# Two best experts by pair counts, the sort of the experts ahead of the gathered rows, the gates' part behind them

## What was changed

The two best experts of a row are no longer found by two rounds of maximum, comparison and tie-break. For each pair of the eight logits it is counted how many experts stand ahead of one (greater, or equal with a lower number), and chosen is a count under 1.5. The old two rounds (two_best) are still computed, for the gates alone, later. The sort (turns) comes directly behind the first picks, ahead of turned_rows; its second half, which turns gates, marks and ranks into the visiting order, becomes a function of its own (turn_columns) and runs behind the gates.

```diff
@@ -336,7 +336,7 @@
     lg, eq, key, oh1, oh2, lg2 = (per_expert() for _ in range(6))
     GATE_AT = cut[0]
     gate, marks, rank = (per_expert() for _ in range(3))
-    chosen = lg
+    chosen = lg2
     gcol = small[:, col(KD):cut[0]]
     psc = small[:, col(2):cut[0]]
     m1, m2, kk, gap, e2, g1, g2 = (small[:, col(TT):cut[0]] for _ in range(7))
@@ -1577,6 +1577,12 @@
                     unit(DCH - 1, t, 0, more=False)
                 low_aT(DU - 1, 1)
 
+            def rows_of_8(a):
+                return a.unsqueeze(1).broadcast_to([P, EXPERTS, EXPERTS])
+
+            def columns_of_8(a):
+                return a.unsqueeze(2).broadcast_to([P, EXPERTS, EXPERTS])
+
             def over_e(a):
                 return a.unsqueeze(2).broadcast_to([P, TT, EXPERTS])
 
@@ -1587,7 +1593,7 @@
                     drain(V_.tensor_copy(hT_route[:, 4:8, t * P:(t + 1) * P], bank_k(1, f"fT{t}1")), 1, f"fT{t}1")
                     link(inverse((1, "o"), "x", t))
 
-                revb = rev.unsqueeze(1).broadcast_to([P, TT, EXPERTS])
+                link(V_.tensor_tensor(by_turn[:, :, :], columns_of_8(turn_no), rows_of_8(turn_no), ALU.is_gt))
                 wait_full(dve, 1, "logits")
                 for t in range(TT):
                     ins = V_.tensor_scalar(lg[:, t, :], jb(1, "logits")[:, t * EXPERTS:(t + 1) * EXPERTS], rs["x", t], None,
@@ -1595,19 +1601,20 @@
                 drain(ins, 1, "logits")
                 wait_drained(dve, 1, "logits")
 
-                def top(src, m, oh):
-
-                    link(V_.tensor_reduce(m, src, AX.X, ALU.max))
-                    link(V_.tensor_tensor(eq, src, over_e(m), ALU.is_equal))
-                    link(V_.tensor_tensor(key, eq, revb, ALU.mult))
-                    link(V_.tensor_reduce(kk, key, AX.X, ALU.max))
-                    link(V_.tensor_tensor(oh, key, over_e(kk), ALU.is_equal))
-
-                top(lg, m1, oh1)
-                link(V_.scalar_tensor_tensor(lg2, oh1, NEG, lg, ALU.mult, ALU.add))
-                top(lg2, m2, oh2)
-                V_.tensor_tensor(chosen, oh1, oh2, ALU.add).then_inc(chosen_ready, 1)
-                V_.tensor_tensor(gap, m2, m1, ALU.subtract).then_inc(gap_ready, 1)
+                for t in range(TT):
+                    V_.tensor_tensor(products[:, t, :, :], rows_of_8(lg[:, t, :]), columns_of_8(lg[:, t, :]), ALU.is_gt)
+                    last = V_.tensor_tensor(products[:, TT + t, :, :], rows_of_8(lg[:, t, :]), columns_of_8(lg[:, t, :]), ALU.is_equal)
+                link(last)
+                for t in range(TT):
+                    last = V_.tensor_tensor(products[:, TT + t, :, :], products[:, TT + t, :, :], by_turn[:, :, :], ALU.mult)
+                link(last)
+                link(V_.tensor_tensor(products[:, 0:TT, :, :].rearrange("p t e f -> p (t e f)"),
+                                      products[:, 0:TT, :, :].rearrange("p t e f -> p (t e f)"),
+                                      products[:, TT:2 * TT, :, :].rearrange("p t e f -> p (t e f)"), ALU.add))
+                link(V_.tensor_reduce(eq.rearrange("p t e -> p (t e)"), products[:, 0:TT, :, :].rearrange("p t e f -> p (t e) f"),
+                                      AX.X, ALU.add))
+                V_.tensor_scalar(chosen.rearrange("p t e -> p (t e)"), eq.rearrange("p t e -> p (t e)"), 1.5, None, ALU.is_lt)\
+                    .then_inc(chosen_ready, 1)
                 dve.wait_ge(chosen_ready, 1)
                 for t in range(TT):
                     last = V_.tensor_scalar(marks[:, t, :], chosen[:, t, :], rs["x", t], None, ALU.mult)
@@ -1618,6 +1625,23 @@
                 drain(V_.tensor_copy(count, rk[:, TT * EXPERTS:(TT + 1) * EXPERTS]), 1, "ranks")
                 wait_drained(dve, 1, "ranks")
 
+            def two_best():
+
+                revb = rev.unsqueeze(1).broadcast_to([P, TT, EXPERTS])
+
+                def top(src, m, oh):
+
+                    link(V_.tensor_reduce(m, src, AX.X, ALU.max))
+                    link(V_.tensor_tensor(eq, src, over_e(m), ALU.is_equal))
+                    link(V_.tensor_tensor(key, eq, revb, ALU.mult))
+                    link(V_.tensor_reduce(kk, key, AX.X, ALU.max))
+                    link(V_.tensor_tensor(oh, key, over_e(kk), ALU.is_equal))
+
+                top(lg, m1, oh1)
+                link(V_.scalar_tensor_tensor(lg2, oh1, NEG, lg, ALU.mult, ALU.add))
+                top(lg2, m2, oh2)
+                V_.tensor_tensor(gap, m2, m1, ALU.subtract).then_inc(gap_ready, 1)
+
             def gates():
 
                 dve.wait_ge(e2_ready, 1)
@@ -1630,23 +1654,20 @@
 
             def turns():
 
-                def rows(a):
-                    return a.unsqueeze(1).broadcast_to([P, EXPERTS, EXPERTS])
-
-                def columns(a):
-                    return a.unsqueeze(2).broadcast_to([P, EXPERTS, EXPERTS])
-
                 link(V_.scalar_tensor_tensor(key_no, count, float(EXPERTS), tie, ALU.mult, ALU.add))
-                link(V_.tensor_tensor(by_pair[:, :, :], rows(key_no), columns(key_no), ALU.is_gt))
+                link(V_.tensor_tensor(by_pair[:, :, :], rows_of_8(key_no), columns_of_8(key_no), ALU.is_gt))
                 link(V_.tensor_reduce(turn, by_pair[:, :, :], AX.X, ALU.add))
-                link(V_.tensor_tensor(by_turn[:, :, :], rows(turn), columns(turn_no), ALU.is_equal))
-                link(V_.tensor_tensor(by_pair[:, :, :], by_turn[:, :, :], rows(rev), ALU.mult))
+                link(V_.tensor_tensor(by_turn[:, :, :], rows_of_8(turn), columns_of_8(turn_no), ALU.is_equal))
+                link(V_.tensor_tensor(by_pair[:, :, :], by_turn[:, :, :], rows_of_8(rev), ALU.mult))
                 link(V_.tensor_reduce(order, by_pair[:, :, :], AX.X, ALU.add))
                 link(V_.tensor_scalar(order, order, -1.0, float(EXPERTS), ALU.mult, ALU.add))
                 V_.tensor_copy(order_int, order).then_inc(order_ready, 1)
+
+            def turn_columns():
+
                 columns6 = small[:, GATE_AT:GATE_AT + 3 * TT * EXPERTS].rearrange("p (a e) -> p a e", e=EXPERTS)
                 for a in range(3 * TT):
-                    last = V_.tensor_tensor(products[:, a, :, :], by_turn[:, :, :], rows(columns6[:, a, :]), ALU.mult)
+                    last = V_.tensor_tensor(products[:, a, :, :], by_turn[:, :, :], rows_of_8(columns6[:, a, :]), ALU.mult)
                 link(last)
                 link(V_.tensor_reduce(turned_columns[:, :, :].rearrange("p a r -> p (a r)"),
                                       products[:, :, :, :].rearrange("p a r e -> p (a r) e"), AX.X, ALU.add))
@@ -1791,9 +1812,11 @@
             attention(1)
             route()
             picks([0], rank, marks, [0])
+            turns()
+            turned_rows([0])
+            two_best()
             gates()
-            turned_rows([0])
-            turns()
+            turn_columns()
             for of, c in ITEMS:
                 if (of, c) == (LAST, 0):
                     dve.wait_ge(routed, 1)
```

More of the change, by code:

```diff
@@ L1596, in route @@
                 wait_drained(dve, 1, "logits")
+                for t in range(TT):
[12 more added lines that the diff above has]
+                    .then_inc(chosen_ready, 1)
+                dve.wait_ge(chosen_ready, 1)
+                for t in range(TT):
+                    last = V_.tensor_scalar(marks[:, t, :], chosen[:, t, :], rs["x", t], None, ALU.mult)
+                link(last)
+                wait_full(dve, 1, "ranks")
+                rk = jb(1, "ranks")
+                V_.tensor_copy(rank, rk[:, 0:TT * EXPERTS].rearrange("p (t e) -> p t e", t=TT))
+                drain(V_.tensor_copy(count, rk[:, TT * EXPERTS:(TT + 1) * EXPERTS]), 1, "ranks")
+                wait_drained(dve, 1, "ranks")
+            def two_best():
+                revb = rev.unsqueeze(1).broadcast_to([P, TT, EXPERTS])
                 def top(src, m, oh):
```

## The program it belongs to

```python
def moe_swiglu(h, w_router, w_gate, w_up, w_down):
    logits = jnp.einsum('bsd,de->bse', h, w_router).astype(jnp.float32)
    top_val, top_idx = lax.top_k(logits, TOP_K)          # TOP_K = 2 of 8
    gates = jax.nn.softmax(top_val, axis=-1)
    combine = jnp.sum(jax.nn.one_hot(top_idx, N_EXPERTS, dtype=jnp.float32) * gates[..., None], axis=-2)
    out = jnp.zeros_like(h)
    for e in range(N_EXPERTS):                           # w_gate, w_up: 1024 x 3584, w_down: 3584 x 1024 each
        out = out + combine[..., e:e + 1] * swiglu(h, w_gate[e], w_up[e], w_down[e])
    return out
```

## The kernel as it stood

| | us, unless marked |
|---|---|
| median of 3 runs (lowest to highest) | 1231.77 (1231.27 to 1233.06) |
| profiled execution, its own time | 1233.44 |
| its span | 1231.3 |
| TensorE busy | 1193.1 (97%) |
| VectorE busy | 317.7 (26%) |
| ScalarE busy | 261.0 (21%) |
| TensorE waiting for down weights in the ring, 440 us on | 2.9 (3 times) |
| second gathering by TensorE starts at | 437.97 |
| HBM read | 416.92 MB |
| DMA rate from 600 to 700 us | 419 GB/s |
| DMA rate from 405 to 410 us | 16 GB/s |

### Its profile

How to read it: one execution, slowest core, us unless ns; L and a number is a source line. 1 busy time by engine, 2 the same in 40 slices (tenths; PEclk the granted TensorE clock), 3 DMA queues, 4 the chain that set the end, 5 groups by cost and what they waited for, 6 DMA issues and landing times. The chain is left out here.

```text
span 1231.3 us, 17277 instructions
## 1 busy us (share of the span) xinstructions
PE 1193.1 (97%) x7182; PEld 631.1 (51%) x7182; DVE 317.7 (26%) x550; ACT 261.0 (21%) x443; POOL 22.9 (2%) x48
## 2 busy tenths in 40 slices
PE   9999999998998999999999999999999989999996
PEld 6977888886887443334334333334333323433332
DVE  6786554546684110000010001101001000100102
ACT  6566444335563001000100001010000001001101
POOL 3000000001200000000000000000000000000000
PEclk9989999998999999999999999999999989999999
DMA  9429555624657699999999999999999999999994
GB/s 337 164 68 320 194 172 201 238 75 136 216 206 306 285 423 423 419 413 420 423 422 419 415 419 424 424 419 424 417 416 421 420 425 418 425 418 415 422 423 192
DMA packets 94540, 419.07 MB, mean 340 GB/s; under 512 B 11936, under 2 KB 39344, under 8 KB 71936
## 3 DMA queue, kind: packets, MB, share of 16 engines
q1 hardware_dynamic: 92288, 412.51, 83.4%
q0 software_dynamic: 1888, 5.41, 1.4%
q10 hardware_dynamic: 288, 0.07, 0.0%
HBM read 416.92 MB, written 1.05 MB: 339 GB/s over the span
## 5 line engine op out<-in xcount | busy, mean ns | idle before, releaser
L2285 PE MATMUL bank<-ring,xT 128*64 128x384 f32 (+1 forms) x2048 | 401.4, 544 | 0.0
L2285 PEld LDWEIGHTS bank<-ring,xT 128*64 128x64 f32 x2048 | 142.1, 137 | 250.9 <-issue 248.0
L2319 PE MATMUL bank<-ring,aT_main 128*64 128x512 f32 x896 | 197.9, 594 | 2.9 <-DMA ring<-in_w_down_e 2.9
L2319 PEld LDWEIGHTS bank<-ring,aT_main 128*64 128x64 f32 x896 | 62.5, 137 | 128.6 <-issue 122.4
L2278 PE MATMUL bank<-ring,xT 128*32 128x384 f32 (+1 forms) x1024 | 106.0, 547 | 5.5 <-DMA ring<-in_w_gate_e 5.0
L1846 PE MATMUL bank<-hi,eT_hi 128*128 128x512 f32 x176 | 70.4, 400 | 1.7 <-DVE eT_lo L1548 1.7
L1850 PE MATMUL bank<-hi,eT_lo 128*128 128x512 f32 x176 | 68.8, 391 | 0.0
L1849 PE MATMUL bank<-lo,eT_hi 128*128 128x512 f32 x176 | 68.7, 390 | 0.0
L2278 PEld LDWEIGHTS bank<-ring,xT 128*32 128x32 f32 x1024 | 28.9, 109 | 70.1 <-issue 61.4
L1519 DVE TENSOR_TENSOR lo<-raw_pair,hi 128x2048 fp32r<-128x2048 f32 x22 | 50.2, 2291 | 24.7 <-ACT hi L1112 24.7
L2309 PE MATMUL bank<-ring,aT_extra 128*32 128x256 f32 x896 | 51.7, 381 | 0.0
(11 more groups left out here) (251 smaller groups left out, 1286.4 us busy)
## 6 DMA issues: line engine op xcount, KB each, us to landing
ring<-in_w_down_e SPq DMA_DIRECT2D x40, 2048.0 KB, 26.7
ring<-in_w_gate_e SPq DMA_DIRECT2D x64, 1024.0 KB, 23.1
ring<-in_w_up_e SPq DMA_DIRECT2D x64, 1024.0 KB, 21.9
ring<-in_w_gate_e SPq DMA_DIRECT2D x64, 768.0 KB, 23.1
ring<-in_w_up_e SPq DMA_DIRECT2D x64, 768.0 KB, 27.3
ring<-in_w_down_e SPq DMA_DIRECT2D x32, 1024.0 KB, 23.3
raw_pair<-in_w_gate_d SPq DMA_DIRECT2D x11, 1024.0 KB, 5.3
raw_pair<-in_w_up_d SPq DMA_DIRECT2D x11, 1024.0 KB, 7.8
```

Of the source, the lines that this page charges most:

```text
L2285: last = mm(main[s][j * MAIN:(j + 1) * MAIN, 0:w], xt[:, k, 0:MAIN], piece[:, (2 * j + s) * w:(2 * j + s + 1) * w], start=(k == 0), stop=( ...
L2319: last = mm(D_MAIN[j * MAIN:(j + 1) * MAIN, :], aT_main[:, a:a + MAIN], piece[:, (k % 2) * D + j * BK:(k % 2) * D + (j + 1) * BK], start=( ...
```

## Expected

Weight transfers were taken to bound the kernel from the first expert on. Sort 7.4 us earlier plus chain 0.6 us gave 8.0 us, of which 7.5 us was taken to arrive: 1224.3 us, range 1222.0 to 1227.5.

## On the chip

New time over old: 0.9966, so close to no change.

The changed kernel takes 1228.3 us (median of 9 runs, 1223.2 to 1230.94); the kernel before, run beside it, 1231.77 us. The ratio is 0.9966 with a 95% interval of 0.9951 to 0.998. It is faster by about a third of a per cent, some 4 us of the 1231.8, about half of what was forecast. The profiled execution's span is 1227.7 us (1231.3 before).

A forecast was written before the change was run, and what follows sets the result against it.

The forecast's parts named there:

- the kernel is bound by the stream: From the first expert on, weight transfers bound the kernel at 419 GB/s, so its end moves with the stream's start.
- the sort behind the pick brings the order 7.4 us earlier: Routing: the sort begins behind the pick, ending at 398.60, instead of behind expert 0's rows at 406.06; 7.4 us earlier.
- the pair counts bring 0.6 us: Routing, first maximum to chosen: fewer but wider operations, 1.9 us in place of 2.47, 0.6 us less.
- the ring costs "up to 2 us": Expert 0's wide rows: after six pieces the stream waits for TensorE, up to 2 us; 7.5 of 8.0 us taken to arrive.
- TensorE had 8.5 us to give: TensorE has about 7.9 us of waiting plus 0.6 us to give, so nearly all of the 8.0 us can arrive.
- The strongest way to no gain: Ring soon full, only the chain's 0.6 us left, eaten by later first gathering: 1231.5 us; chance of within 0.2% 0.04.

## Looking back

### Why the forecast of 1224.3 us was wrong

**The main cause.** The change let the stream of weights restart 7.47 us earlier (401.43 in place of 408.90), and the ring gave 3.9 us of it back. From the restart to the end the kernel before takes 822.4 us and the changed one 826.3. 7.47 less 3.9 is 3.6 us, the difference of the spans (1231.3 to 1227.7) and about that of the medians, 3.5 us (the two profiled executions took 1233.44 and 1229.96 us, each 1.7 us more than the median of its kernel). The ring holds 22 pieces; a further one goes out only when TensorE has used an old one, and TensorE works through the wide rows of expert 0 (64 main rows and 32 overflow rows, two passes over each piece) more slowly than the stream delivers. These are its rows in the changed kernel, four pieces of 1 MB to a pair of lines:

```profile
405.31 3.64 PE L2301 MATMUL bank<-ring,xT 128*32 128x512 f32 x32 [0.45 <-DVE xT L1707]
408.88 7.09 PE L2308 MATMUL bank<-ring,xT 128*64 128x512 f32 x32
415.90 3.64 PE L2301 MATMUL bank<-ring,xT 128*32 128x512 f32 x32
...
437.08 4.61 PE L2223 MATMUL bank<-pick,x 128*128 128x160 f32 x32
441.62 1.92 PE L2301 MATMUL bank<-ring,xT 128*32 128x512 f32 x16
```

Four pieces (4.19 million bytes) take it 415.90 less 405.31, 10.59 us, which is 396 GB/s against the stream's 420, and the gathering of the second expert's rows takes another 4.54 us in which it uses no piece. The stream, further ahead of it than before, had too few transfers in flight between 440 and 490 us and had to go at TensorE's pace: 402 GB/s from 440 to 460 and 344 from 480 to 490, in place of 421 and 427. Three runs show that this is the cause. With some 12.7 us of TensorE's work on expert 0's overflow rows left out, the changed kernel kept 421 GB/s and more where it had lost them, went from restart to end in 822.1 us and took 1223.0 us (ratio 0.9948, 0.9923 to 0.9972). The same cut in the kernel before did nothing (822.3 and 1232.3 us). And with the restart of the changed kernel held back by 3.6 us the time stayed, at 1227.5 us (ratio 0.9975 to the kernel before, for 0.9966), and restart to end was 822.0 us again. In the three kernels with the full work and the sort directly behind the pick, the stretch from the first transfer of down weights, which TensorE's progress releases, to the end is alike: 811.6, 811.1 and 811.0 us, whatever the restart.

**That the kernel is bound by the stream: right.** Five kernels whose rate never fell there go from the restart to the end in 822.0 to 822.4 us, and in two of them TensorE has some 12.7 us less to do. Where the rate does fall, the stream is held for 50 us by TensorE's freeing of places, and what it loses there stays lost. The Trainium skill, "DMA: Bandwidth & Descriptors", section "Where 436 GB/s comes from", puts the ceiling of the 16 SBUF ports at 435.2 GB/s. By that figure, as an estimate, a full stream has 3 to 4% left at most. The traces agree over windows of 100 us: from 500 to 1100 us the rate is 417 to 422 GB/s in every kernel. Over 10 us the measurement can stand above it: 439 GB/s from 490 to 500 us in the kernel with only the order moved.

**That the sort behind the pick brings the order 7.4 us earlier: right.** From the start of the pick to the end of the cast it was 9.89 us and is 2.34, 7.55 less. (The 7.47 us in all are these 7.55, plus 1.16 because this execution came to the logits earlier, at 392.28 for 393.44, less 1.24 because the way from the logits to the pick was longer in it, 5.83 us for 4.59; the next point tells of that.) Some 1.6 us of it belong to the one execution from which it was read: the gathering that the sort waited for ran at a granted clock of 0.52 and took 7.01 us. In the kernel with the pair counts but the old order it took 5.41 us, and pick to cast was 8.29 us. Moving the order alone, with the two best still found in two rounds, took 1229.0 us, ratio 0.9978: most of the gain, within what such runs can tell.

**That the pair counts bring 0.6 us: right for the chain, nothing for the time.** Logits to chosen fell from 2.47 to 1.88 us. But in the profiled execution of the changed kernel TensorE ran its filler matmuls ahead of the ranks (16 products of the identity that nobody uses) at half the clock. They took 3.76 us in place of 2.03 and ended near 395.8, when chosen had been ready since 394.55. From the copy of the logits to the first ranks matmul it was 3.30 us, more than the 2.92 before. With the fillers at the full clock, in the kernel with the pair counts but the old order, it was 2.33 us. That kernel's ratio was 0.9999 (0.998 to 1.0019). Either way 0.6 us are below what the runs can show.

**That the ring costs "up to 2 us", taken as half a microsecond: this is the step that failed.** The mechanism was named, and so were the 22 places, but the term was mis-sized: it measured 3.9 us. The prediction put the tight place in TensorE's passes over expert 0's wide rows, but had no measured room for it and so no price. The stretch in which the lead is used up is 440 to 490 us. The kernel before already showed where the room is short: its gate transfers issued from 455 to 476 us land 14.7 us after issue, where the page of the profile gives 22 to 27 us as the medians over the whole stream. How far these 14.7 us could shrink it did not show; the runs did. In the kernels with the full work, the more the restart runs ahead of the first transfer of down weights, which waits for TensorE, the sooner the same gate transfers land: with 8.1 us between the two 14.7 and 14.6 us after issue, with 11.1 us (the restart held back) 11.6, with 14.7 and 15.2 us 8.8 and 9.0. At 11.6 the rate held; at 9 it fell, as the engines are then short of queued work. So about 3 us of further lead were free, and the change took 6.58 (14.65 us between the two, where it was 8.07).

**That TensorE had 8.5 us to give (7.9 of waiting and the 0.6 of the shorter chain): not what limited the gain, so not tested to the full.** It still waits 6.4 us for gate and down weights in the changed kernel. What was missing was not waiting to remove but transfers in flight.

**The strongest way to no gain** was that the ring fills at once and only 0.6 us are left. It was the right danger; it came true by half, 3.9 us of 7.47.

### What to carry to other kernels

When a stream that sets the end is to start earlier, look for the place where the time from issue to landing is shortest. Only part of that time can be given away: here 3.1 of 14.7 us cost nothing and 5.9 cost the rate. Whatever the stream moves ahead beyond that is wasted unless the consumer also frees the buffers earlier. Measure such a change by the time from the restart to the end in the trace; here it was the same to 0.4 us over five kernels, one trace of each, while the run times of one kernel scattered by 8 us and more. And cut work from the engine that frees the buffers, once with the change and once without it: only the pair tells a full ring from a busy engine.

### What the runs showed of the hardware

Executions differed by more than the change is worth, and TensorE's granted clock differed with them. Up to the routing all kernels here run the same code, yet the copy of the logits starts at 393.24 us in the kernel with the order alone and at 389.47 in that with the pair counts alone. The windows from 0 to 380 us of the two:

```profile
0.00:380.00 380.00, 364.51 (x1846) 307.03 (x1847) 235.22 (x344) 194.21 (x304) 21.36 (x48) 0.98 0.57 192
```

```profile
0.00:380.00 380.00, 361.79 (x1865) 304.23 (x1866) 235.57 (x346) 195.13 (x306) 22.82 (x48) 1.00 0.58 196
```

A mean clock of 0.98 against 1.00 goes with these 3.8 us. Between executions of one and the same kernel it was alike: those of the changed kernel with a mean clock of 0.987 took 1229.96 and 1230.94 us, that with 0.995 took 1223.2 us. In the routing itself the fillers, which are there so that TensorE is busy, ran at one level or the other from one execution to the next; this row is the changed kernel's at half the clock (0.50 granted from 390 to 395 us):

```profile
392.02 3.76 PE L2186 MATMUL bank<-ident 128*128 128x128 f32 x16
```

In the kernel before, and in the two others whose fillers ran at the full clock, the same 16 matmuls took 2.03 us. The Trainium skill, "TensorE: Matmul & The Clock Gate", section "Part 1: The HAM clock gate", gives that gate two states, 1.2 and 2.4 GHz; the rows agree, 3.76 us being nearly twice 2.03. Why the fillers ran at the low level in four of the seven profiles was not tested.
